# A two-layer trunk with a mixture of experts: separate semaphores for overflow blocks, and one of two row gathers moved ahead

**Trace summary.** One profiled execution on the slowest core, in us unless ns is written; L12 is line 12 of the kernel. 1 busy time (PEld: TensorE's weight loads), 2 busy tenths in 40 slices (PEclk: granted clock), 3 DMA queues, 4 the chain that ended last, 5 costly groups with the idle time before them and its releaser, 6 DMA issues.

```text
span 1856.7 us, 22996 instructions
## 1 busy us (share of the span) xinstructions
PE 1619.0 (87%) x8880; PEld 1362.7 (73%) x8880; DVE 1096.8 (59%) x1826; ACT 729.6 (39%) x1003; POOL 786.8 (42%) x291
## 2 busy tenths in 40 slices
PE   5799987899899988999649998879999988999992
PEld 5688775668777768888548877656877776888881
DVE  5426557665756655777451454776475565487774
ACT  1333234433323242667333323443332224257660
POOL 2344444155474534444234434315436454434441
PEclk9999988899999999999869999879999999899996
DMA  8245344236554228899442232222332322779994
GB/s 284 69 136 163 101 143 152 82 105 180 175 155 159 68 84 290 302 382 381 169 162 91 85 112 79 91 71 68 125 120 85 108 71 83 283 275 381 382 356 160
DMA packets 249209, 314.22 MB, mean 169 GB/s; under 512 B 8448, under 2 KB 196480, under 8 KB 249088
## 3 DMA queue, kind: packets, MB, share of 16 engines
q1 hardware_dynamic: 231568, 255.38, 41.7%
q10 hardware_dynamic: 12368, 38.35, 5.3%
q0 software_dynamic: 5152, 18.88, 2.8%
HBM read 268.54 MB, written 44.04 MB: 168 GB/s over the span
## 4 chain that ended last, share of the span: by engine, by line
PE 53%; DVE 24%; DMA 7%; POOL 6%; ACT 6%; issue 4%; ACTq 1%; DVEq 0%; SPq 0%; POOLq 0%
PE pj L454 13%; PE pj L455 13%; PE pj L456 13%; PE ov L625 4%; DVE hT_lo L1690 4%; POOL w_lo L1855 3%; ACT hT_hi L926 3%; DMA raw<-in_w_in 2%; PE tr L617 2%; DVE ada_part L1308 2%; DVE val L1761 2%; POOL merged L1883 2%; DVE hT_lo L1714 2%; DVE aux L1499 2%; PE sc L609 1%
## 5 line engine op out<-in xcount | busy, mean ns | idle before, releaser
L454 PE MATMUL pj<-w_hi,hT_hi 128*128 128x256 f32 (+3 forms) x1744 | 620.6, 356 | 21.7 <-POOL w_lo L1855 15.5
L1855 POOL TENSOR_TENSOR w_lo<-raw,w_hi 128x2048 fp32r<-128x2048 f32 (+2 forms) x85 | 390.8, 4598 | 551.2 <-ACT w_hi L926 551.1
L455 PE MATMUL pj<-w_lo,hT_hi 128*128 128x256 f32 (+3 forms) x1744 | 599.8, 344 | 0.0
L456 PE MATMUL pj<-w_hi,hT_lo 128*128 128x256 f32 (+3 forms) x1744 | 599.6, 344 | 0.0
L454 PEld LDWEIGHTS pj<-w_hi,hT_hi 128*128 128x128 f32 x1744 | 339.4, 195 | 78.9 <-POOL w_lo L1855 22.0
L456 PEld LDWEIGHTS pj<-w_hi,hT_lo 128*128 128x128 f32 x1744 | 337.4, 193 | 37.3
L455 PEld LDWEIGHTS pj<-w_lo,hT_hi 128*128 128x128 f32 x1744 | 338.4, 194 | 32.5 <-issue 0.5
L926 ACT ACTIVATE w_hi<-raw 128x2048 fp32r<-128x2048 f32 (+2 forms) x94 | 178.3, 1896 | 194.5 <-PE pj L456 136.3
L1849 POOL TENSOR_TENSOR raw<-raw,cond 128x1024 f32<-128x1024 f32 x80 | 152.7, 1915 | 158.3 <-DMA raw<-in_w_ada 158.3
L1308 DVE TENSOR_REDUCE ada_part<-raw 128x128 f32<-128x1024 f32 x80 | 158.5, 1981 | 1.3 <-POOL raw L1849 1.3
L1067 ACT ACTIVATE logit<-logit,mneg 128x128 f32<-128x128 f32 (+1 forms) x96 | 54.0, 563 | 215.6 <-DVE mneg L1492 215.6
(11 more groups left out here) (321 smaller groups left out, 2608.8 us busy)
## 6 DMA issues: line engine op xcount, KB each, us to landing
raw<-in_w_in SPq DMA_DIRECT2D x48, 1024.0 KB, 6.2
raw<-in_w_ada SPq DMA_DIRECT2D x80, 512.0 KB, 4.0
y_rows<-val ACTq DMA_DIRECT2D x34, 512.0 KB, 6.9
x_rows<-mask SPq DMA_DIRECT2D x23, 512.0 KB, 8.0
raw<-in_e_up SPq DMA_DIRECT2D x11, 1024.0 KB, 14.4
gate<-in_e_up SPq DMA_DIRECT2D x11, 1024.0 KB, 13.9
gate<-in_e_gate SPq DMA_DIRECT2D x10, 1024.0 KB, 13.1
merged<-in_e_down SPq DMA_DIRECT2D x10, 1024.0 KB, 12.4
```

The lines of the kernel that those rows point to most:

```text
L454: nc.tensor.matmul(dst, sta[0], mov[0], start=first, stop=False)
L455: nc.tensor.matmul(dst, sta[0], mov[1], start=False, stop=False)
L456: return nc.tensor.matmul(dst, sta[1], mov[0], start=False, stop=final)
L1855: nc.gpsimd.tensor_tensor(wlo(p), raws(p), whi(p).bitcast(F32), ALU.subtract).then_inc(*ev("w_low_by_pool", p))
```

**Timings so far.**

| What | Value |
|---|---|
| Median of three runs | 1863.85 us |
| The profiled execution, its own time | 1858.6 us |
| Its span | 1856.7 us |
| TensorE busy | 1619.0 us (87%) |
| VectorE busy | 1096.8 us (59%) |
| ScalarE busy | 729.6 us (39%) |
| GpSimd busy | 786.8 us (42%) |
| Bytes moved | 314.22 MB, mean 169 GB/s |
| Stores of `y_rows` | 34 of 512 KB (16 in layer 0, 18 in layer 1) |
| Gathers of `y_rows` | 16 of 512 KB, 8 in each layer |

**Computes.**

```python
def moe_ffn(h, router_w, router_b, w_gate, w_up, w_down, sh_gate, sh_up, sh_down):
    scores = jax.nn.sigmoid((h @ router_w).astype(jnp.float32))
    ...
    _, local = lax.top_k(in_group, TOP_K)          # 2 of 16 experts for each token
    idx = grp[..., None] * EXPERTS_PER_GROUP + local
    w = jnp.take_along_axis(scores, idx, axis=-1)
    w = w / jnp.sum(w, axis=-1, keepdims=True)
    combine = jnp.sum(jax.nn.one_hot(idx, N_EXPERTS, dtype=jnp.float32) * w[..., None], axis=-2).astype(h.dtype)
    out = swiglu(h, sh_gate, sh_up, sh_down)       # the shared expert
    for e in range(N_EXPERTS):
        out = out + combine[..., e:e + 1] * swiglu(h, w_gate[e], w_up[e], w_down[e])
    return out
...
        x = x + g_f * moe_ffn(h, ...)
```

**Patch.** Overflow blocks count on semaphores of their own for each layer, and an unused one gives no signal: waits stand inside the branches, and each engine signals once when it has left the blocks. VectorE orders each token's two rows by number. The smaller one can't lie in the last block, so it is gathered into tiles of its own (`early`) as soon as the blocks before the last are stored; the larger one is gathered after the last store. VectorE adds all smaller rows first, then the larger ones. ScalarE's conversion of a block's down weights moves ahead, before the store of the block before it.

```diff
-    first = len(cnt.signals)
+    outer, cnt.scope = cnt.scope, f"_over{l}"
     with engine.If(used > j - N_EXP):
         yield
-    totals = {}
-    for sem, by in cnt.signals[first:]:
-        totals[sem.num] = sem, by + totals.get(sem.num, (sem, 0))[1]
-    signals = list(totals.values())
-    with engine.Else():
-        if compute:
-            engine.drain().then_inc(*signals[0])
-            signals = signals[1:]
-        for sem, by in signals:
-            engine.sem_inc(sem, by)
+    if otherwise:
+        with engine.Else():
+            otherwise()
+    cnt.scope = outer
...
+        early = [qT[:].rearrange("p h c -> p (h c)")[:, D_MODEL:2 * D_MODEL], qn[:].rearrange("p t h d -> p (t h d)")[:, 0:D_MODEL]]
+        early += [work[:, i:i + 2, :].rearrange("p a c -> p (a c)") for i in (0, 2)]
...
                 from_block(0)
+                pe.drain().then_inc(*ev("experts_left_by_pe", l))
+                pe.wait_ge(*af("experts_left_by_act", l))
+                pe.wait_ge(*af("experts_left_by_dve", l))
+                last.clear()
...
                         if j >= 1:
-                            high_until(q_of["down_e", l, j - 1])
                             act.wait_ge(*af("tr_full", ("aT_e", l, j - 1)))
...
                         if j + 1 < BLOCKS:
                             high_until(q_of["up_e", l, j + 1])
+                        if j < BLOCKS:
+                            high_until(q_of["down_e", l, j])
                         if j >= 1:
                             y = y_blk[(j - 1) % 2]
                             act.wait_ge(*af("pj2_free", ("y0", l, j - 1)))
                             act.wait_ge(*af("pj3_free", ("y", l, j - 1)))
...
+            def order(l):
+
+                row = [few[:, 5 + i, :] for i in range(2)]
+                low, high, first_low, first_high, a, b = (few[:, i, :] for i in (0, 1, 2, 3, 4, 7))
+                nc.vector.tensor_tensor(low, row[0], row[1], ALU.min)
+                nc.vector.tensor_tensor(high, row[0], row[1], ALU.max)
+                nc.vector.tensor_tensor(first_low, row[0], row[1], ALU.is_lt)
+                step(nc.vector.tensor_tensor(first_high, row[0], row[1], ALU.is_ge), ("order", l, 0))
+                nc.vector.tensor_copy(rows_o[:, 0, :], low)
+                nc.vector.tensor_copy(rows_o[:, 1, :], high).then_inc(*ev("rows_ordered", l))
+                for i, m in enumerate(((first_low, first_high), (first_high, first_low))):
+                    nc.vector.tensor_tensor(a, w_tok[:, 0, :], m[0], ALU.mult)
+                    step(nc.vector.tensor_tensor(b, w_tok[:, 1, :], m[1], ALU.mult), ("order", l, 1 + 2 * i))
+                    step(nc.vector.tensor_tensor(w_ord[:, i, :], a, b, ALU.add), ("order", l, 2 + 2 * i))
...
+                order(l)
                 dve.wait_ge(*af("experts_known", l))
...
                 for t in range(NT):
                     xs = x[:, t, :]
-                    dve.wait_ge(*af(f"gathered0_{t}", l))
-                    step(nc.vector.scalar_tensor_tensor(out=xs, in0=gate[:, t, :], scalar=w_tok[:, 0, t:t + 1], in1=xs,
-                                                        op0=ALU.mult, op1=ALU.add), ("mix", l, t))
+                    dve.wait_ge(*af("gathered0", l))
+                    nc.vector.scalar_tensor_tensor(out=xs, in0=early[t], scalar=w_ord[:, 0, t:t + 1], in1=xs,
+                                                   op0=ALU.mult, op1=ALU.add).then_inc(*ev("dve_step", ("mixed", l, t)))
+                for t in range(NT):
+                    xs = x[:, t, :]
+                    dve.wait_ge(*af("dve_step", ("mixed", l, t)))
                     dve.wait_ge(*af(f"gathered1_{t}", l))
-                    nc.vector.scalar_tensor_tensor(out=xs, in0=merged[:, t, :], scalar=w_tok[:, 1, t:t + 1], in1=xs,
+                    nc.vector.scalar_tensor_tensor(out=xs, in0=gate[:, t, :], scalar=w_ord[:, 1, t:t + 1], in1=xs,
                                                    op0=ALU.mult, op1=ALU.add).then_inc(*ev("x_ready", (l + 1, 0, t)))
...
+                def end_of(blocks):
+
+                    for j in (blocks - 3, blocks - 2):
+                        pool.wait_ge(*af(f"y_stored{j % 2}", (l, j)))
+                    for t in range(NT):
+                        pool.indirect_dma_start(early[t], None, y_rows,
+                                                bass.IndirectOffsetOnAxis(ap=rows_o[:, 0, t:t + 1], axis=0)).then_inc(*gathered[t])
+                    j = blocks - 1
+                    pool.wait_ge(*af(f"y_stored{j % 2}", (l, j)))
+
                 def from_block(j):
 
-                    pool.wait_ge(*af("w_high", q_of["up_e", l, j]))
-                    with if_used(cnt, pool, used, j):
+                    with if_used(cnt, pool, used, l, j, otherwise=lambda: end_of(j)):
                         low_until(q_of["up_e", l, j])
                         if j + 1 < BLOCKS:
                             from_block(j + 1)
+                        else:
+                            end_of(BLOCKS)
 
                 from_block(N_EXP)
-                for i in range(2):
-                    j = BLOCKS - 1 - i
-                    pool.wait_ge(*af(f"y_stored{j % 2}", (l, j)))
-
-                for t in range(NT):
-                    for i in range(2):
-                        pool.indirect_dma_start((gate, merged)[i][:, t, :], None, y_rows,
-                                                bass.IndirectOffsetOnAxis(ap=rows_i[:, i, t:t + 1], axis=0)).then_inc(
-                            *ev(f"gathered{i}_{t}", l, 16))
+                pool.drain().then_inc(*ev("experts_left_by_pool", l))
+                for t in range(NT):
+                    pool.indirect_dma_start(gate[:, t, :], None, y_rows,
+                                            bass.IndirectOffsetOnAxis(ap=rows_o[:, 1, t:t + 1], axis=0)).then_inc(
+                        *ev(f"gathered1_{t}", l, 16))
```

More of the change, by code:

```diff
@@ L99, in __init__ @@
         self.known, self.seen, self.total, self.sems = known, {}, {}, {}
-        self.signals = []
+        self.scope = ""
     def begin(self, nc, ctx):
@@ L108, in sem, with scoped @@
         return self.sems[name]
+    def scoped(self, name):
+        if not self.scope:
+            return name
+        for banks, pair in ((("sc0_", "sc1_"), "sc01_"), (("pj0_", "pj1_"), "pj01_"), (("pj2_", "pj3_"), "pj23_")):
+            if name.startswith(banks):
+                name = pair + name[4:]
+        return name + self.scope
     def event(self, name, key, by=1):
-        self.total[name] = self.total.get(name, 0) + by
         assert (name, key) not in self.seen, (name, key)
+        scoped = self.scoped(name)
+        self.total[scoped] = self.total.get(scoped, 0) + by
         full = (name.replace("_free", "_full"), key)
-        self.seen[name, key] = self.seen[full] if name.endswith("_free") else self.total[name]
-        self.signals.append((self.sem(name), by))
-        return self.signals[-1]
+        count = self.seen[full][1] if name.endswith("_free") else self.total[scoped]
+        self.seen[name, key] = scoped, count
+        return self.sem(scoped), by
     def part(self, name, key, by=1):
-        self.total[name] = self.total.get(name, 0) + by
-        self.signals.append((self.sem(name), by))
-        return self.signals[-1]
+        scoped = self.scoped(name)
+        self.total[scoped] = self.total.get(scoped, 0) + by
+        return self.sem(scoped), by
     def after(self, name, key):
@@ L129, in after, with if_used @@
             return self.sem(name), 1
-        return self.sem(name), self.known[name, key]
+        scoped, count = self.known[name, key]
+        return self.sem(scoped), count
 @contextmanager
-def if_used(cnt, engine, used, j, compute=True):
+def if_used(cnt, engine, used, l, j, otherwise=None):
     if j < N_EXP:
@@ L215, in low_by_dve, with of_extra_down, high_name @@
         return pieces[q][0] in ("gate_e", "down_e") and (pieces[q][0], pieces[q][2]) != ("gate_e", 0)
+    def of_extra_down(q):
+        return pieces[q][0] == "down_e" and pieces[q][2] >= N_EXP
+    def high_name(q):
+        return "down_high" if of_extra_down(q) else "w_high"
     def low_name(q):
+        if of_extra_down(q):
+            return "down_low_by_dve"
         return "w_low_by_dve" if low_by_dve(q) else "w_low_by_pool"
@@ L247, in trunk @@
         merged = sb("merged", [P, NT, D_MODEL])
-        logit = [sb(f"logit{i}", [P, 512]) for i in range(3)]
-        probT = sb("probT", [P, 512])
+        work = sb("work", [P, 4, 512])
+        logit = [work[:, i, :] for i in range(3)]
+        probT = work[:, 3, :]
         aux = sb("aux", [P, HEADS, 512])
@@ L383, in block_of, with leaves @@
             return pieces[q][2] if pieces[q][0].endswith("_e") else 0
+        def leaves(p, q):
+            return p is not None and pieces[p][0].endswith("_e") and not (
+                pieces[q][0].endswith("_e") and pieces[q][1] == pieces[p][1])
         def pe_done(q):
```

(97 more changed lines are left out.)

126 lines of the change are left out of this document (64 added, 62 removed).

**Outcome.** Change in run time: -0.35%.

The changed kernel takes 1855.19 us (median of six runs, 1850.49 to 1859.92), the kernel before 1863.15 us in its runs beside it. The ratio is 0.9965, with a 95% interval of 0.995 to 0.9979: about 8 us less in median, and 4 to 9 us by the interval. Forecast were 1844.5 us and a range from 1837 to 1853.

What follows compares the result with a forecast made beforehand. The prediction took TensorE and the DMA engines as both full in the steady expert stage. Its terms, 16 + 3 + 1.5 + 2 - 3 - 0.5 = 19 us, took 1863.85 to 1844.8, rounded to 1844.5 us, range 1837 to 1853.

Steps and rivals of the forecast that it cites:

- The gathers: End of each layer: four of the gathers moved under the last block, at 2.0 us each, save 16 us in all.
- What the early gathers do to the last store: Last block of the layers: early gathers share the DMA engines with the last store, costing 0.5 us.
- The start of the last gathers: Layer 0, last product to first gather: a direct wait on the store cuts 3.55 us of issue to about 2, saving 1.5 us once.
- The last step: Last block: down weights converted ahead of the store, with no signals to give, save about 1.5 us per layer.
- The blocks up to the last store but one: Expert blocks: earlier down-weight conversion gives little in each middle block, 1 us per layer for the first and last few.
- The ordering: Ordering each token's two rows: some dozen small dependent operations on busy VectorE, on the path, cost 1.5 us per layer.
- The other side: Early gathers delay last block's weights and store by their saving; ordering costs some 3 us per layer; near 1868 us; slower 0.03.

**Why the prediction was right in direction and too large in size.**

The main cause of the measured gain is the one forecast: four of a layer's eight row gathers leave the stretch behind the last store. With GpSimd's drain moved behind the gathers the changed kernel took 1852.57 us; with all eight gathers put back behind the last store as well it took 1863.13 us, 10.6 us more, with a ratio to the kernel before of 1.0018 (0.9997 to 1.004) instead of 0.9942 (0.9915 to 0.9969), 14 us by the ratios. So the other parts of the change, gains and losses taken together, bring nothing that can be measured. The forecast of 1844.5 us and of at most 1853 us failed because it put what the moved gathers cost at the end of a layer at almost nothing: the last store lands later beside them, and a drain stands ahead of the gathers that are left.

**The gathers, forecast 16 us: right.** The forecast took four transfers fewer at 2.0 us each, in two layers. From the first gather behind the last store to the end of the last addition the trace went from 19.87 to 12.86 us and from 19.75 to 11.40 us: 15.4 us.

**What the early gathers do to the last store, forecast 0.5 us: the step that failed.** I took the last block as room enough for them. It isn't: from the first early gather to the last store's issue there are 6.4 us (1823.71 to 1830.12 in layer 1), and four gathers take over 10 us to land (VectorE's first addition, which waits for all four, begins at 1834.21). The store then shares the DMA engines with them. The windows of the two kernels around layer 0's last store (span; busy us of PE, PEld, DVE, ACT, POOL; granted clock; DMA share; GB/s) show it, first before, then after:

```profile
918.00:920.00 2.00, 0.00 (x0) 0.00 (x0) 0.14 (x1) 0.00 (x0) 0.00 (x0) 1.00 0.50 197
920.00:922.00 2.00, 0.00 (x0) 0.00 (x0) 0.00 (x0) 0.00 (x0) 0.00 (x0) 0.84 0.20 78
```

```profile
920.00:922.00 2.00, 1.37 (x5) 0.77 (x3) 0.67 (x2) 0.00 (x0) 0.56 (x1) 0.83 0.90 320
922.00:924.00 2.00, 0.00 (x0) 0.00 (x0) 0.10 (x1) 0.82 (x1) 0.00 (x0) 1.00 0.97 322
924.00:926.00 2.00, 0.00 (x0) 0.00 (x0) 0.00 (x0) 0.46 (x1) 0.00 (x0) 0.53 0.86 338
```

Before the change the store, issued at 918.22, had the DMA engines to itself, with shares of 0.50 and 0.20. After it, issued at 922.19, it meets shares of 0.86 to 0.97. It lands in 5.49 and 5.33 us. With the same kernel but all gathers behind the store it lands in 3.13 and 2.84 us, and with two of the four early and the drain moved it is again down, and the next gather begun, 3.23 us after its issue in layer 0. (That kernel was no faster for it, 1852.28 against 1852.57 us with four early: the two gathers now run behind the store.) So about 2.3 us per layer, 4.6 us in all, were given back: 15.4 less 4.6 is 10.8 us, where the runs with and without early gathers lay 10.6 us apart in median, 14 us by their ratios to the kernel before, and 12.1 us in the ends of their layers. The Trainium skill ("DMA: Bandwidth & Descriptors", section "SWDGE vs HWDGE vs iDMA") says that transfers issued by GpSimd and those issued by ScalarE or SyncE feed different queues inside each DMA engine, which takes them in turn. The longer landing beside the gathers agrees with that.

**The start of the last gathers, forecast 1.5 us faster: wrong.** I counted the wait for the unused blocks' signals in layer 0 as gone, and it went: with all gathers behind the last store and the drain behind them all, the first gather came 3.74 us after the store's issue there, 1.6 us sooner than the 5.34 us before the change. But I didn't price GpSimd's own drain, which the change puts ahead of these gathers, and which was in the diff. In layer 1 the landing was followed by the gather after 0.78 us before, and 2.37 us after the change. With the drain behind the gathers the gap was 0.86 us in layer 0, and the time from the last store to the last addition 2.9 us shorter over both layers; the whole took 1852.57 us, 2.6 us less, which the intervals of the times alone don't show. From the last store to the first gather, the store's delay and the drain together, the change lost 6.0 us (2.2 and 3.8), where I had forecast 1.0 us of gain; 4.6 us of delay and 2.9 us of drain less the 1.6 us of the signals are 5.9 of them. These 7 us are most of the 10.7 us between forecast and measurement.

**The last step, forecast 3 us: right, a little low.** From the last store but one to the last it went from 11.37 to 9.77 us and from 12.35 to 9.81 us, 4.1 us in all. With the conversion put back behind the store it was 11.39 and 11.15 us: all of the gain in layer 0 and 1.3 of 2.5 us in layer 1 are the conversion's. The other 1.2 us fit the signals that are gone, which wasn't tried by itself. One reading behind this term was wrong: I put ScalarE's idle 4.26 us ahead of the conversion down to the unused blocks' signals. The chain of waits of layer 1 before the change shows most of it as a wait for the block's own product:

```profile
1816.85 0.70 DVE val L1761
...
1817.70 0.33 ACTq L1200
...
1818.69 1.92 ACT hT_hi L926
```

The result was ready at 1817.55 and its store issued at 1817.70; only 0.66 us lie between the end of that and the conversion, against 0.10 us at the same place in layer 0.

**The blocks up to the last store but one, forecast 2 us: mis-sized.** They gained nothing: 159.54 to 159.26 us in layer 0, 182.40 to 183.90 us in layer 1. I named TensorE and the DMA engines as full, and counted 1 us per layer for the first and last few blocks all the same. Both are full after the change too (windows as above, first before, then after):

```profile
780.00:880.00 100.00, 97.52 (x678) 86.81 (x677) 75.24 (x77) 68.55 (x69) 48.88 (x10) 1.00 1.06 381
```

```profile
780.00:880.00 100.00, 97.53 (x676) 86.97 (x675) 94.55 (x77) 72.05 (x69) 45.32 (x10) 1.00 1.06 382
```

In these 100 us TensorE waits ten times, 2.5 us in all, each time for GpSimd's low part, before and after alike. By these waits some 0.25 us of a step of 10.35 us are in the hands of another engine, and the rest is TensorE's own. In layer 1 a few of the last steps are longer, up to 12.13 us before and 11.37 us after the change; ScalarE waits there for weights to land, up to 2.0 us in both.

What the earlier conversion did can be read beside this. VectorE's low part of the down weights and GpSimd's low part of the up weights, in a middle block, first before, then after the change:

```profile
801.70 4.88 POOL L1855 TENSOR_TENSOR w_lo<-merged,w_hi 128x2048 fp32r<-128x2048 f32 x1 [5.47 <-ACT w_hi L926]
...
806.10 2.63 DVE L1690 TENSOR_TENSOR hT_lo<-merged,hT_hi 128x2048 fp32r<-128x2048 f32 x1 [2.47 <-ACT hT_hi L926]
```

```profile
797.22 4.88 POOL L1901 TENSOR_TENSOR w_lo<-raw,w_hi 128x2048 fp32r<-128x2048 f32 x1 [5.48 <-ACT w_hi L954]
...
799.76 4.49 DVE L1733 TENSOR_TENSOR hT_lo<-gate,hT_hi 128x2048 fp32r<-128x2048 f32 x1 [0.61 <-ACT hT_hi L954]
```

GpSimd's operation (the upper line) ends at 806.58 before and 802.10 after, VectorE's at 808.73 and 804.25: 2.15 us later in both. The earlier conversion lets VectorE begin 1.9 us sooner, and its operation is then 1.9 us longer, since it ends as long after GpSimd's as before. Without a GpSimd operation beside it (at 909.22 before the change) it takes 2.29 us. The Trainium skill ("SBUF — State Buffer", section "SBUF: two separate sides") says that VectorE, with two inputs in SBUF, and GpSimd share one pair of ports, held for a whole instruction. The 2.15 us, the same for both starts, agree with it. The step stays 10.35 us, and the chain of waits of the changed kernel runs in a loop through ScalarE's high part and GpSimd's low part of the up weights and TensorE's products, here one round of it:

```profile
815.93 1.92 ACT w_hi L954
817.91 4.90 POOL w_lo L1901
822.85 0.39 PE pj L477
...
826.28 1.92 ACT w_hi L954
```

Which of the three, this loop, TensorE or the weight stream, would set the step alone was not tried; by the busy times they lie so close together that little was left for an earlier conversion to give.

**The ordering, forecast 3 us lost: right.** VectorE's first low part of gate weights came 1.78 and 0.82 us later after the load of the first block's rows, 2.6 us. With the twelve small operations that order the rows moved to where VectorE waits anyway, the first block began within 0.15 us of where it did before the change, and the kernel took 1848.25 us, 6.9 us less. The traces account for some 2.5 us of that; the rest is open.

Summed over the expert parts of both layers, from the load of the first rows to the last addition, the traces give 15.4 - 6.0 + 4.1 - 1.2 - 2.6 = 9.7 us, against 8 us between the medians. The 19 us of the forecast had the same list but for the drain, with the price of the store's delay far too low. The other side, a kernel slower than before because the early gathers give back all that they save, did not come: they gave back 4.6 of 15.4 us.

**What to carry to other kernels.**

Work moved under another stage is free only if it is done before that stage's own last transfer: compare the time until that transfer is issued with the time until the moved ones land (6.4 us against over 10 us here), and count what is left over as a delay of the transfer on the path. Price every synchronisation that a change adds at the point where it stands, a drain among them: moved behind the gathers, it left the chain. And a small dependent sequence belongs where its engine waits, not at the head of a pipelined loop. And where TensorE is busy 97.5 of 100 us, price work that is made ready sooner for it at nothing; it gained nothing here.

**What the runs showed of the hardware.**

- A drain on GpSimd behind gathers that it had just issued took long. With four gathers ahead of it, the last issued at 924.23 us, nothing was issued for 6.30 us, about until they had landed (VectorE's first addition, which waited for all four, began at 930.15, and the next gather at 931.46); in layer 1 it was 6.31 us. Behind gathers that were already down it took 1.14 and 1.44 us. Whether it waits for the transfers themselves wasn't tried by itself.
- An earlier start of a VectorE operation beside a GpSimd one made it longer and not earlier in its end: 2.63 us against 4.49 us, ending 2.15 us after GpSimd's in both, where it takes 2.29 us alone.
- A store of 512 KB landed in 2.74 to 3.13 us with no gathers beside it, and in 4.09 to 5.57 us beside four gathers of the same size, the first of them issued 5.9 to 8.0 us ahead of it.
